# One more expert with a rank given in advance: its first weight is loaded during the output projection

### Which function is being tuned?

```python
probs = jax.nn.softmax(logits, axis=-1)          # 1024 tokens, 32 experts in 4 groups
gidx = lax.top_k(gscore, 1)[1]                   # the best group of a token
top_p, local = lax.top_k(in_group, TOP_K)        # its two best experts in that group
experts = gidx * EXPERTS_PER_GROUP + local
...
def expert_block(args):
    xb, e = args
    return (jax.nn.silu(xb @ w1[e]) * (xb @ w3[e])) @ w2[e]
...
out = jnp.einsum('nk,nkd->nd', weights.astype(h.dtype), y_assign)
```

### What does the change do?

Three experts instead of two get their ranks in advance: expert 2 has rank 2. With that the sixth unit of the stream (unit 5, w1 of rank 2) has a known address, and it is issued ahead of the stores of tile 5 of the output projection, instead of behind `order_ready`. Its slot lies where the mixer's input weights were. The key constants are made for `FIXED` experts by a loop that is not changed.

```diff
-    FIXED, WIDE, COUPLES = 2, 18, 7
+    FIXED, WIDE, COUPLES = 3, 18, 7
...
             sp.wait_ge(S["blk"], BLOCKS)
             for t in range(TILES):
-                if t < 5:
+                if t < 6:
 
                     assert stream[t][2] < FIXED and t * UNIT + UNIT <= E_AT
                     load_unit(t, stream[t][2])
...
-            load_unit(5, expert_of(stream[5][2]))
             for n in range(7, len(stream)):
                 load_unit(n, expert_of(stream[n][2]))
```

### Where does the old version spend its time?

How to read it: one execution, slowest core, us unless ns; L and a number is a source line. 1 busy time by engine, 2 the same in 40 slices (tenths; PEclk the granted TensorE clock), 3 DMA queues, 4 the chain that set the end, 5 groups by cost and what they waited for, 6 DMA issues and landing times.

```text
span 1133.2 us, 12731 instructions
## 1 busy us (share of the span) xinstructions
PE 1007.7 (89%) x4904; PEld 667.5 (59%) x4904; DVE 571.3 (50%) x881; ACT 344.5 (30%) x489; POOL 146.8 (13%) x135
## 2 busy tenths in 40 slices
PE   4798999999999999982799999999999999899820
PEld 2477988878898455551566464645546454554500
DVE  2588643425642354455666373536437362544637
ACT  5511125222222121111553342514224251423312
POOL 2000000001100001114012112202102011010112
PEclk9899999999999999975699999999999999999975
DMA  9829411111305364242588999999999999999755
GB/s 369 300 67 364 154 38 38 38 38 38 112 1 204 149 241 186 75 149 53 179 336 334 411 421 428 426 427 425 423 420 417 399 430 398 412 382 413 290 223 231
DMA packets 52559, 295.82 MB, mean 261 GB/s; under 512 B 11129, under 2 KB 23434, under 8 KB 36114
## 3 DMA queue, kind: packets, MB, share of 16 engines
q1 hardware_dynamic: 43634, 274.00, 60.8%
q0 software_dynamic: 7712, 16.80, 3.9%
q10 hardware_dynamic: 1152, 4.19, 0.9%
HBM read 278.55 MB, written 25.85 MB: 269 GB/s over the span
## 4 chain that ended last, share of the span: by engine, by line
PE 72%; DMA 14%; DVE 7%; ACT 3%; issue 2%; DVEq 1%; POOL 1%; SPq 0%; ACTq 0%; POOLq 0%
PE bank L958 10%; DMA place_dt_float<-in_exp_w_dram 10%; PE bank L1100 9%; PE bank L1081 6%; PE bank L1076 5%; PE bank L1070 5%; PE bank L1073 4%; PE bank L799 4%; PE bank L794 4%; PE bank L795 3%; PE bank L796 3%; PE bank L800 3%; PE bank L801 3%; DVE place_dt_float32r L1864 2%; PE bank L1106 2%
## 5 line engine op out<-in xcount | busy, mean ns | idle before, releaser
L1864 DVE TENSOR_TENSOR place_dt_float32r<-place_dt_float,place_dt_float32r 128x4096 fp32r<-128x4096 f32 x36 | 159.1, 4419 | 53.4 <-ACT place_dt_float32r L1349 53.4
L1349 ACT CAST place_dt_float32r<-place_dt_float 128x4096 fp32r<-128x4096 f32 x36 | 130.1, 3615 | 166.0 <-DMA place_dt_float<-in_exp_w_dram 136.5
L1100 PE MATMUL bank<-place_dt_float,arena 128*128 128x512 f32 x288 | 127.9, 597 | 1.7 <-issue 1.7
L696 POOL DMA_INDIRECT y_dram<-arena,slot_i x25 | 61.7, 2467 | 438.7 <-DVE arena L1875 438.7
L958 PE MATMUL bank<-arena 128*128 128x512 f32 x256 | 113.0, 595 | 0.1
L1081 PE MATMUL bank<-place_dt_float,tail_dt_float 128*64 128x512 f32 x448 | 99.2, 595 | 0.0
L799 PE MATMUL bank<-low_r 128*128 128x256 f32 (+1 forms) x320 | 93.7, 293 | 0.0
L607 POOL TENSOR_TENSOR stats<-stats,half 128x1 f32<-128x1 f32 (+1 forms) x34 | 31.1, 916 | 482.9 <-DVE stats L1395 456.1
L1100 PEld LDWEIGHTS bank<-place_dt_float,arena 128*128 128x128 f32 x288 | 53.2, 190 | 63.8 <-issue 62.3
L800 PE MATMUL bank<-low_r 128*128 128x256 f32 (+1 forms) x320 | 90.8, 284 | 0.0
L801 PE MATMUL bank<-low_r 128*128 128x256 f32 (+1 forms) x320 | 90.8, 284 | 0.0
(11 more groups left out here) (254 smaller groups left out, 1419.7 us busy)
## 6 DMA issues: line engine op xcount, KB each, us to landing
place_dt_float<-in_exp_w_dram SPq DMA_DIRECT2D x96, 2048.0 KB, 22.2
arena<-in_w_ada_dram SPq DMA_DIRECT2D x24, 1024.0 KB, 9.1
low<-in_w_in_dram SPq DMA_DIRECT2D x11, 1024.0 KB, 5.5
arena<-y_dram SPq DMA_DIRECT2D x3, 2048.0 KB, 16.9
arena<-in_x_dram SPq DMA_DIRECT2D x2, 2048.0 KB, 7.9
arena<-in_w_out_dram SPq DMA_DIRECT2D x2, 2048.0 KB, 7.9
arena<-in_x_dram SPq DMA_DIRECT2D x8, 512.0 KB, 3.7
x_dram<-arena SPq DMA_DIRECT2D x8, 512.0 KB, 2.6
```

What stands on the lines that cost most here:

```text
L1100: mm = pe.matmul(bank[5 + j][:], hT_sb[:, k, :], ws[0][:, k, cols], start=(k == 0), stop=(k == KF - 1))
L1349: act.copy(part_hi[0 if kind == "w1" else 1], alias[F32][n % SLOTS]).then_inc(S["w_hi"], 1)
L1864: TT(alias[F32R][n], alias[F32][n], part_hi[j].bitcast(F32), ALU.subtract).then_inc(S["w_lo"], 1)
```

### What were the times without the change?

| what | value |
|---|---|
| median of three runs | 1134.8 us (1134.29 to 1135.12) |
| profiled execution: time / span | 1135.03 us / 1133.2 us |
| TensorE matmul (PE), busy | 1007.7 us, 89% |
| VectorE (DVE) / ScalarE (ACT), busy | 571.3 us / 344.5 us |
| chain that ended last | PE 72%, DMA 14%, DVE 7%, ACT 3% |
| expert weights | 96 loads of 2048 KB, median 22.2 us from issue to landing |

### What did the forecast say?

The prediction took gather latency to bound the passage to the experts and DMA the kernel from about 620 us; 1134.8 us less 4.2 us for the quieter gather gave 1130.6 us, range 1128.0 to 1133.6.

### What happened to the run time?

The kernel needs nearly the same time, 0.42% less.

The changed kernel took 1129.95 us (median of ten runs, 1126.8 to 1134.81) against 1135.02 us of the kernel before beside it (1134.29 to 1137.22). The ratio is 0.9958, with a 95% interval of 0.9943 to 0.9972: 5.1 us faster. A second submission of the same kernel gave 1129.70 against 1133.59 us, a ratio of 0.9974 (0.9959 to 0.9988).

The account below looks back on a forecast made before the run.

Parts of the forecast that it names:

- the gather's delay by the load: First gather, router to experts: 2 MB load issued just ahead takes a share of its 9.03 us; moving it gains 4.2 us.
- The size of the gather without the load: First gather of token rows: estimated at 4.8 us, from the last scatter's 3.18 us plus issue and three more gathers.
- When the load was issued: Ahead of the first gather: register read at 530.7 us, unit 5's load after it, just before the gather at 532.25 us.
- No cost where the load went: Output projection: the moved 2 MB cost nothing, DMA being 0.06 busy at 470 to 480 us with TensorE saturated.
- The gain reached the end: DMA-limited stretch from about 620 us: slack of 0.44 at 575 to 580 us lets it begin 4.2 us earlier.
- The slower end: Expert 2's wide rank pushes an expert above 64 tokens into a couple; overflow loop, about 1610 us; chance of slower 0.08.

### Why was the prediction right, and what it left out?

The prediction was that the load of one 2 MB expert weight, issued just ahead of the first gather of token rows, holds up that gather; that moving the load to the output projection makes the gather about 4.2 us shorter; and that this reaches the end, 1130.6 us.

**The main cause is the gather's delay by the load.** The gather took 9.03 us with the load ahead of it and 4.62 us with the load moved away, and TensorE, which has nothing else to do there, waited 7.9 us for it instead of 12.0. Four runs show that it is this and nothing else in the edit:

- With the load put back behind the ranking, together with a register read that puts its issue near the moment of before, and expert 2 still at rank 2, the gather took 9.71 us and the kernel 1135.91 us against 1133.69 (ratio 0.9997 to 1.0032): the rank, and the order of experts that comes with it, bring no gain.
- With the load put back without a register read ahead of it, it was issued 2.7 us ahead of the gather instead of 1.6; the gather took 7.59 us, and the kernel 1132.65 us against 1134.37: a part of the delay, a part of the gain.
- With the load held until the gather's rows had been turned, in the kernel before, the time was 1129.63 us against 1134.37 us: the whole gain with a later weight, so it does not come from having the weight early.
- With a second 2 MB load issued ahead of the gather it took 12.81 us, and the kernel 1138.72 us against 1134.37.

**The size of the gather without the load** was estimated at 4.8 us, from the last scatter's 3.18 us with its issue and three gathers behind it. Two profiles of the changed kernel gave 4.62 and 4.92 us, and the one with the load held until after the gather 5.72. That term of the sum was right for the changed kernel; how much of it the issue and the three gathers behind it take, for which no row was given, no run separates.

**When the load was issued.** The prediction took SyncE's move at 530.7 us for the read of the expert's number into a register. The move stands at the load itself; the read (L553) comes 1.2 us earlier (name, operation, times in ns, start in us):

```profile
L553 SPq TENSOR_LOAD <-order_i x1: 478/478/478, 529.5 to 529.5; - x1
L553 SPq FUSED_REGOPS  x1: 181/181/181, 530.1 to 530.1; - x1
L553 SPq SEQ_ASSERT  x1: 37/37/37, 530.3 to 530.3; - x1
```

What was drawn from it holds: the load was issued at 530.69 us, 1.6 us ahead of the gather.

**No cost where the load went.** None was expected in the output projection, from the stretch at 470 to 480 us with a DMA share of 0.06; the load ran at 450 to 460 us, where the share rose from 0.16 to 0.60, with TensorE busy for all 10 us both times. The first gather started at 531.59 and 532.71 us in two profiles of the changed kernel, and at 532.25 us before.

**The gain reached the end, as argued.** One expert load holds the chain for 28 to 29 us from 810 us on, and DMA is 1.01 busy; a reader might expect the DMA queue to swallow a gain ahead of it. It did not: the last scatter started 7.77 us earlier where the first down projection had started 7.32 us earlier, and with two loads 4.41 us of delay came out as 4.21. The reason given fits the rows before: DMA isn't yet full at the start (0.44 busy at 575 to 580 us), and SyncE's loads wait for matmuls that free their slots (us in total, times, longest):

```profile
SPq L527 <- PE bank L1076: 194.2, 33, 23.3
```

The passing on is not exact: in two profiles, the one with the load put back without a register read and the one with added idle matmuls, about 1 us of the gain was lost between 745 and 800 us, where DMA is full.

**The slower end did not come.** The fear was that expert 2 would take a wide pass from an expert with more than 64 tokens, for some 1610 us; the kernel's 1129.95 us have no room for that loop.

**What the prediction left out is TensorE's clock.** It subtracted the gather alone. In the profile after, 7.7 us are missing from the span, of which 5.1 us are the gather's earlier end, 2.2 us come in the first two passes and 0.4 us later. In those passes the matmuls ran at the full clock from 545 us on (1.00, 2.0 us a group) instead of partly at the lower of the two levels (0.74 granted at 560 to 565 us, 2.9 us a group). These 2.2 us are not a sure part of the gain. The profiled executions took less than the medians (1127.27 and 1128.44 us, with medians of 1129.95 and 1129.70), and with the load held behind the gather the matmuls took 2.96 us again although the rows came only 0.5 us later than in the second profile of the changed kernel. So the sum, at a gain of 4.2 us against 5.1 and 3.9 measured, came out near without this term. Over the ten runs of the changed kernel the mean granted clock went from 0.951 at 1126.8 us to 0.941 at 1134.81 us. The moment at which the clock rose again differed between profiles with nearly the same start, in the second of the changed kernel and then with the load held:

```profile
545.00:550.00 5.00, 4.95 (x20) 3.65 (x20) 2.91 (x1) 2.11 (x2) 0.00 (x0) 0.91 0.00 0
```

```profile
545.00:550.00 5.00, 5.00 (x15) 3.88 (x15) 3.40 (x1) 2.60 (x2) 0.00 (x0) 0.61 0.79 332
```

The Trainium skill, TensorE: Matmul & The Clock Gate, section Part 1: The HAM clock gate, says that the chip's watch over TensorE's activity runs free of the kernel's start, so that the moment of the rise differs from run to run. The traces agree as far as one profile per kernel can (0.91 granted at 545 to 550 us in the one, 0.61 in the other, with TensorE back at work at 537.68 and 538.18 us). An attempt to hold the clock with idle matmuls failed: it was 1.00 at 535 to 540 us and 0.54 in the five microseconds after, at the start of which TensorE waited for ScalarE. In that profile the clock also fell to 0.79 at 1070 to 1075 us and cost the last down projection 1.7 us, so this stretch is not the only place where it moves the time. How much of the spread is the clock of the first two passes stays open.

### What carries over to other kernels?

A transfer of 0.5 MB on which an engine waits should not find a bulk load just ahead of it: look at what is issued in the few microseconds before (1.6 us here), and move that load either way, earlier into a stretch with idle DMA or behind the short transfer. To judge whether a gain ahead of a DMA-bound stretch survives, see whether DMA is full from the start of that stretch, or still waits for buffers that the sped-up work frees.

### What did the runs show of the hardware that was not expected?

- A gather issued by GpSimd took 4.62, 9.03 and 12.81 us with no, one and two loads of 2 MB issued by SyncE just ahead of it: 4.4 us for the first, 3.8 us for the second. With one load it ended at 541.28 us, 0.2 us after the load had landed; with two it ended at 545.79 us, some 1.6 us before the second had. While the second load ran, from 541.5 to 545 us, the load got 87 packets and the gathers 86, but these were 1.43 MB of the load and 0.05 MB of the gathers. The Trainium skill, DMA: Bandwidth & Descriptors, section Queues, rings and completion order, says that each DMA engine takes turns between queues, packet by packet. The traces agree, with 87 packets against 86 in that stretch. Equal turns gave the gathers few bytes here because their packets are small, some 0.6 KB in the mean against 16 KB.
- Reading an expert's number into a register ahead of a load (0.48 us for the read, 0.22 us for the two instructions behind it) put off the load's issue by 0.8 to 1.1 us. From the start of VectorE's write of the order to the issue of the load it took 0.23 us without the read (528.80 to 529.03 us), and 1.06 and 1.37 us with it (529.39 to 530.45, 529.32 to 530.69).
